# Entry of the first mixture of experts: selection and gather first, the bias sums in the middle of the mixture

## What was changed

- The selection (`sel`) is taken from the comparison that finds the chosen experts, not from the finished weights; ranks, the first selection (`vector_pick`) and the first gather of rows follow it. Weights, flags and counts come after.
- The rows of the first block of 128 are turned back ahead of the second block's router sums, and copied by ScalarE ahead of the exponentials.
- The two halves of the condition's product 5 move: the first into the wait for the second block, the second behind the first gather. Its results are kept in a place of their own (`MRG`), and the gate's broadcasts move to expert 14.
- The bias sums `y0` with the turn of `CMB` move to expert 14, where they are added to `YV`; expert 0's spread starts `YV` by a copy. `B2` is loaded at the entry, behind `B1R`.
- The banks are no longer set to zero.
- The gather is cut into `gather_rows` and `gather_weights`; the second mixture takes its selection one step earlier.

```diff
@@ -217,7 +217,8 @@
     ODT, OST = A(6144, 4, 256), A(7168, 4, 256)
     WR1, SK, SV, WAXo = A(8192, 8, 32), A(9216, 2, 128), A(9472, 2, 128), 9728
     WA, WX = A(WAXo, 4, 128), A(WAXo + 512, 4, 128)
-    B2 = A(8960, 1024, part=(0, 32))
+    B2, CT = A(HT, 1024, part=(32, 64)), A(HT + 1024, 256, part=(32, 64))
+    MRG = [A(GMo + 128 * i, 128) for i in range(2)]
...
@@ -250,7 +251,7 @@
     B1R = A(HT, 2048, part=(0, 32))
     L, E, E2 = A(10000, 2, 32), A(10064, 2, 40), A(10144, 2, 40)
     TOP, NM, SM = A(10224, 2, 8), small[:, 104:106], small[:, 106:108]
-    CT, SEL = A(10256, 256, part=(0, 32)), [A(10512, 2, 32), A(2872, 2, 32)]
+    SEL = [E2[:, :, 0:32], A(2872, 2, 32)]
...
@@ -292,6 +293,7 @@
     wkv = kpn(a["w_mem_kv_2"][0])
 
     LATE = {1: (2, 1), 5: (3, 0), 9: (3, 1)}
+    LATE_BIAS = 14
...
@@ -749,44 +751,64 @@
                 t.e.wait_ge(x.sem, m)
             t.e.nop().then_inc(x.sem, x.n - m)
 
+    def tensor_rows(t, w, tb):
+
+        for g in range(2):
+            b = w.claim("rows", 1, tb, g)
+            for i in range(4):
+                ins = t.e.transpose(b[:, TB(i)], HV[:, 4 * g + i, TB(tb)], ident)
+            pe["rows", 1, tb, g] = t(ins)
+
     def tensor_route(t, w, m, W, n, cap):
         b = w.claim("rt", m)
         t.wait_ge((s_rt, s_r2)[m - 1], got["rt", m])
         name = ("h2", "h4")[m - 1]
         t.wait_ge(s_dve, dve[name, 0])
         pe["rt", m, 0] = w.sums(b[:, 0:n], [(HV[:, k, TB(0)], W[:, k, :]) for k in range(8)])
+        if m == 1:
+            tensor_rows(t, w, 0)
         tensor_turned(t, w, name, 1, XS)
+        if m == 1:
+            tensor_ada(t, w, 5, 0)
         t.wait_ge(s_dve, dve[name, 1])
         pe["rt", m, 1] = w.sums(b[:, 64:64 + n], [(HV[:, k, TB(1)], W[:, k, :]) for k in range(8)])
-        for k in range(0, 8, 2):
-            b = w.claim("rows", m, k)
-            for i in range(2):
-                for tb in range(2):
-                    ins = t.e.transpose(b[:, TB(2 * tb + i)], HV[:, k + i, TB(tb)], ident)
-            pe["rows", m, k] = t(ins)
         if m == 1:
-            tensor_ada(t, w, 5, 1)
+            tensor_rows(t, w, 1)
+        else:
+            for k in range(0, 8, 2):
+                b = w.claim("rows", m, k)
+                for i in range(2):
+                    for tb in range(2):
+                        ins = t.e.transpose(b[:, TB(2 * tb + i)], HV[:, k + i, TB(tb)], ident)
+                pe["rows", m, k] = t(ins)
         t.wait_ge(s_dve, dve["sel", m])
-        b = w.claim("rk", m)
+        b = w.claim("rk", m, lane=(7,))
         t.wait_ge(s_c2, 16)
         s0, s1 = (SEL[m - 1][:, tb, :] for tb in range(2))
         w.sums(b[:, 0:32], [(upper, s0)])
         w.sums(b[:, 32:64], [(upper, s1), (ones, s0)])
         pe["rk", m] = w.sums(b[:, 64:96], [(ones, s0), (ones, s1)])
 
-    def gather(t, w, m, u, lane):
+    def gather_weights(t, w, m, u, lane):
         b = w.claim("swt", m, u, lane=lane)
         t.wait_ge(s_dve, dve["sel", m, u])
         for i in range(2 if m == 1 else 1):
             for tb in range(2):
                 ins = t.e.transpose(b[:, TB(2 * i + tb)], (SWB, SWB2)[m - 1][:, i, tb, :], ident)
         pe["swt", m, u] = t(ins)
+
+    def gather_rows(t, w, m, u, lane):
+        t.wait_ge(s_dve, dve["pick", m, u])
         t.wait_ge(s_act, act["rows", m])
         for h in range(2):
             b = w.claim("hg", m, u, h, lane=lane)
             for k in range(4):
                 pe["hg", m, u, h, k] = w.sums(b[:, TB(k)], [(XNV[:, tb, TB(4 * h + k)], (SB, SB2)[m - 1][u % 2][:, tb, :])
                                                            for tb in range(2)])
+
+    def gather(t, w, m, u, lane):
+        gather_weights(t, w, m, u, lane)
+        gather_rows(t, w, m, u, lane)
 
     def spread(t, w, m, u, lane):
...
@@ -798,22 +820,10 @@
 
     def tensor_moe1(t, w):
         e = t.e
-        tensor_ada(t, w, 5, 0)
         tensor_route(t, w, 1, WR1, 32, 128)
-        b = w.claim("ct")
-        t.wait_ge(s_dve, dve["cmb", 1])
-        for tb in range(2):
-            ins = e.transpose(b[0:32, TB(tb)], CMB[:, tb, :], ident)
-        pe["ct"] = t(ins)
-        tensor_ada_out(t, w, 5, 0)
-        t.wait_ge(s_dve, dve["ct"])
-        t.wait_ge(s_b2, 16)
-        for tb in range(2):
-            for h in range(2):
-                b = w.claim("y0", tb, h)
-                pe["y0", tb, h] = w.sums(b[:, :], [(CT[:, TB(tb)], B2[:, HALF(h)])])
-        tensor_ada_out(t, w, 5, 1)
-        t.wait_ge(s_dve, dve["banks"])
+        gather_rows(t, w, 1, 0, TL1)
+        gather_weights(t, w, 1, 0, TL1)
+        tensor_ada(t, w, 5, 1)
         t.wait_ge(s_dve, dve["flag", 1])
         t.wait_ge(s_b1, 16)
 
@@ -833,8 +843,22 @@
             either(t, z, count, 64, second_half)
             psp["all", u] = z.n
 
+        def biases():
+
+            for h in range(2):
+                tensor_ada_out(t, w, 5, h, TL1)
+            b = w.claim("ct", lane=TL1)
+            for tb in range(2):
+                ins = e.transpose(b[0:32, TB(tb)], CMB[:, tb, :], ident)
+            pe["ct"] = t(ins)
+            t.wait_ge(s_dve, dve["ct"])
+            t.wait_ge(s_b2, 16)
+            for tb in range(2):
+                for h in range(2):
+                    b = w.claim("y0", tb, h, lane=TL1)
+                    pe["y0", tb, h] = w.sums(b[:, :], [(CT[:, TB(tb)], B2[:, HALF(h)])])
+
         counts = [e.value_load(flag(0))]
-        gather(t, w, 1, 0, TL1)
         for u in range(NE):
             HG, AT_ = HGB[u % 2], ATB[u % 2]
             pick = ident[0:32, u:u + 1].to_broadcast([32, 32])
@@ -906,6 +930,8 @@
             px["l1", u] = x.n
             if u > 0:
                 spread1(u - 1, counts[u - 1])
+            if u == LATE_BIAS:
+                biases()
             pe["at", u, 0] = t(turn_act(0, (0,)))
             if u + 1 < NE:
...
@@ -1646,34 +1672,42 @@
         dve["mg", blk] = v.n
 
     def vector_ranks(v, m, cap):
-        v(v.own.tensor_scalar(SEL[m - 1], CMB, 0.0, None, ALU.not_equal))
-        dve["sel", m] = v.n
-        if m == 1:
-            vector_ada(v, 5, 1)
         v.wait_ge(s_pe, pe["rk", m])
         b = ps("rk", m)
         rk = b[:, 0:64].rearrange("p (b n) -> p b n", b=2)
-        v(v.own.tensor_scalar(CO_, rk, float(cap), None, ALU.is_ge))
-        v(v.own.tensor_tensor(CO_, CO_, CMB, ALU.mult))
         v(v.own.scalar_tensor_tensor(out=RK, in0=rk, scalar=1.0, in1=SEL[m - 1], op0=ALU.add, op1=ALU.mult))
         v(v.own.tensor_scalar(RK, RK, -1.0, None, ALU.add))
+        v.wait_ge(s_c2, 16)
+        vector_pick(v, m, 0)
+        vector_select(v, m, 0)
         if m == 1:
             v(v.own.tensor_copy(CNI.bitcast(I32), b[:, 64:96]))
         F = FLG[m - 1]
         v(v.own.tensor_reduce(F[:, 0:1], b[:, 64:96], AX, ALU.max))
-        read["rk", m] = v.mark()
         v(v.own.tensor_scalar(F[:, 1:2], F[:, 0:1], float(cap), None, ALU.is_gt))
         dve["flag", m] = v(v.own.tensor_copy(F[:, 0:1].bitcast(I32), F[:, 1:2]))
-
-    def vector_select(v, m, u):
+        v(v.own.tensor_scalar(CO_, rk, float(cap), None, ALU.is_ge))
+        read["rk", m] = v.mark()
+        v(v.own.tensor_tensor(CO_, CO_, CMB, ALU.mult))
+
+    def vector_pick(v, m, u):
+
         if u > 1:
             v.wait_ge(s_pe, pe["hg", m, u - 2, 1, 3])
+        if m == 1:
+            k = v(v.own.tensor_tensor(SB[u % 2], bc(iota, 1, [128, 2, 128]),
+                                      RK[:, :, u:u + 1].to_broadcast([128, 2, 128]), ALU.is_equal))
+        else:
+            S = SB2[u % 2].rearrange("p b (x s) -> p b x s", x=4)
+            k = v(v.own.tensor_tensor(S, iota[:, 0:32].unsqueeze(1).unsqueeze(1).to_broadcast([128, 2, 4, 32]),
+                                      RK[:, :, 4 * u:4 * u + 4].unsqueeze(3).to_broadcast([128, 2, 4, 32]),
+                                      ALU.is_equal))
+        dve["pick", m, u] = k
+
+    def vector_select(v, m, u):
...
@@ -1719,8 +1754,8 @@
                 v.e.nop().then_inc(s_dve, v.n - n)
 
     def vector_moe1(v):
+        features_block(v, "h2", 1, A2, mod[:, 1, 0:8])
         vector_ada(v, 5, 0)
-        features_block(v, "h2", 1, A2, mod[:, 1, 0:8])
         v(v.own.memset(E, LOW))
         v.wait_ge(s_pe, pe["rt", 1, 1])
...
@@ -1733,32 +1768,32 @@
         v(v.own.memset(TOP[:, :, 4:8], LOW))
         for tb in range(2):
             v(v.own.match_replace(E2[:, tb, :], TOP[:, tb, :], E[:, tb, :], LOW))
-        v(v.own.tensor_tensor(E2, E2, E, ALU.not_equal))
+        dve["sel", 1] = v(v.own.tensor_tensor(E2, E2, E, ALU.not_equal))
         v.wait_ge(s_act, act["cmb", 1])
         v(v.own.tensor_tensor(CMB, CMB, E2[:, :, 0:32], ALU.mult))
         v(v.own.tensor_reduce(SM, CMB, AX, ALU.add))
         v(v.own.reciprocal(SM, SM))
         dve["cmb", 1] = v(v.own.tensor_tensor(CMB, CMB, bc(SM, 2, [128, 2, 32]), ALU.mult))
         vector_ranks(v, 1, 128)
-        v.wait_ge(s_c2, 16)
-        vector_select(v, 1, 0)
-        v.wait_ge(s_pe, pe["ct"])
```

(94 more changed lines are left out.)

## The computation

```python
def moe_ffn(h):                       # cut to what matters
    logits = h @ w_router + b_router            # 256 x 32
    top, idx = top_k(logits, 4)
    gate = softmax(top)
    for each row and each chosen expert e:
        z = h @ w1[e] + b1[e]                   # 2048 columns: pairs (glu, linear)
        glu, lin = min(z[0::2], 7), clip(z[1::2], -7, 7)
        a = glu * sigmoid(1.702 * glu) * (lin + 1)
        y += gate * (a @ w2[e] + b2[e])
x = x + g_f * moe_ffn(rms_norm(x, norm_ffn) * (1 + sc_f) + sh_f)
```

## The kernel as it stood

| | |
|---|---|
| time, median of 3 runs (lowest to highest) | 2220.59 us (2220.07 to 2225.47) |
| span of the profiled execution, first to last instruction | 2217.9 us |
| mean granted TensorE clock over the span (share of full) | 0.923 |
| PE, DVE, ACT busy over the span | 83%, 36%, 23% |
| 380 to 400 us: PE busy, DMA share, granted clock | 13.64 of 20 us, 0.77, 0.74 |
| 400 to 420 us: PE busy, DMA share, granted clock | 15.46 of 20 us, 0.09, 0.57 |
| 420 to 440 us: PE busy, DMA share, granted clock | 20.00 of 20 us, 0.49, 1.00 |

### Profiler output for the unedited kernel

How to read it: one execution, slowest core, us unless ns; L and a number is a source line. 1 busy time by engine, 2 the same in 40 slices (tenths; PEclk the granted TensorE clock), 3 DMA queues, 4 the chain that set the end, 5 groups by cost and what they waited for, 6 DMA issues and landing times. The chain is left out here.

```text
span 2217.9 us, 28446 instructions
## 1 busy us (share of the span) xinstructions
PE 1836.4 (83%) x11560; PEld 837.1 (38%) x11560; DVE 799.1 (36%) x1601; ACT 506.5 (23%) x1028; POOL 77.1 (3%) x96
## 2 busy tenths in 40 slices
PE   6899999899999988789987898599889855655566
PEld 3655544533443333333332343255544522222221
DVE  2224333334343344343443444478782200000001
ACT  2022311223233133331333323322400200000000
POOL 0000000000000000000000000075000000000000
PEclk9999999799999999989998999799999888777887
DMA  8744349498899799999999999633129299999998
GB/s 284 275 154 169 125 157 349 161 424 357 328 424 372 283 424 422 423 424 392 423 422 424 423 424 423 242 119 125 48 80 377 76 413 426 429 427 427 428 428 336
DMA packets 114821, 713.56 MB, mean 322 GB/s; under 512 B 16799, under 2 KB 21102, under 8 KB 69006
## 3 DMA queue, kind: packets, MB, share of 16 engines
q1 hardware_dynamic: 106208, 704.98, 78.0%
q10 hardware_dynamic: 8398, 5.47, 0.8%
HBM read 709.35 MB, written 1.07 MB: 320 GB/s over the span
## 5 line engine op out<-in xcount | busy, mean ns | idle before, releaser
L854 PE MATMUL ps<-ring,ar 128*32 128x512 f32 x3072 | 373.0, 626 | 59.4 <-DMA ring<-in_w 44.6
L472 PE MATMUL ps<-ar 128*128 128x128 f32 (+5 forms) x1742 | 353.2, 359 | 28.6 <-PEq L750 7.5
L479 PE MATMUL ps<-ring,ar 128*32 128x512 f32 x1152 | 200.0, 713 | 151.9 <-DMA ring<-in_w_gate 79.3
L472 PEld LDWEIGHTS ps<-ar 128*128 128x128 f32 (+2 forms) x1742 | 233.5, 200 | 151.9 <-issue 104.9
L472 PE MATMUL ps<-ring,ar 128*128 128x512 f32 (+2 forms) x592 | 247.2, 577 | 5.0 <-ACT ar L2208 2.6
L854 PEld LDWEIGHTS ps<-ring,ar 128*32 128x32 f32 x3072 | 97.3, 113 | 330.0 <-issue 257.9
L1771 DVE TENSOR_SCALAR ar<-ps 128x256 f32<-128x256 f32 x128 | 54.3, 424 | 433.9 <-PE ps L854 424.6
L866 PE MATMUL ps<-ring,ar 128*32 128x512 f32 x1536 | 175.1, 602 | 0.0
L587 PE MATMUL ps<-ring,ar 128*128 128x512 f32 x384 | 171.7, 598 | 0.0
L472 PEld LDWEIGHTS ps<-ring,ar 128*128 128x128 f32 x592 | 112.5, 191 | 132.9 <-issue 126.4
L2329 ACT ACTIVATE ar<-ps 64x512 f32<-64x512 f32 x256 | 151.5, 592 | 46.5 <-PE ps L866 32.4
(11 more groups left out here) (399 smaller groups left out, 1389.6 us busy)
## 6 DMA issues: line engine op xcount, KB each, us to landing
ring<-in_w SPq DMA_DIRECT2D x192, 2048.0 KB, 20.9
ring<-in_w_gate SPq DMA_DIRECT2D x26, 2048.0 KB, 26.6
ring<-in_w_up SPq DMA_DIRECT2D x24, 2048.0 KB, 26.3
ring<-in_w_down SPq DMA_DIRECT2D x22, 2048.0 KB, 24.1
ring<-in_w_in SPq DMA_DIRECT2D x21, 2048.0 KB, 8.0
ring<-in_w_ada SPq DMA_DIRECT2D x12, 2048.0 KB, 8.7
ar<-in_w_up SPq DMA_DIRECT2D x8, 2048.0 KB, 25.6
ar<-in_w_gate SPq DMA_DIRECT2D x6, 2048.0 KB, 23.5
```

Of the source, the lines that this page charges most:

```text
L472: ins = self.t.e.matmul(o, l, r, start=(i == 0), stop=(i == len(pairs) - 1))
L479: ins = self.t.e.matmul(b[32 * i:32 * i + 32, :], l, r, start=(k == 0), stop=(k == len(steps) - 1))
L854: ins = e.matmul(b[32 * s:32 * s + 32, :], HG[:, 2 * c + r, 32 * n:32 * n + 32], W[:, r, HALF(s)], start=False, stop=(c == 3 and r == 1))
```

## Expected

At the first mixture's entry only a chain was taken to bound the kernel, with the weight ring full and transfers still. 2220.6 - 17 (entry) + 1 (expert 14) was put at 2204.5 us, range 2199 to 2212.

## On the chip

New time over old: 0.9943, so faster.

The changed kernel takes 2210.74 us (median of 4 runs, 2209.54 to 2211.14) against 2222.19 us of the kernel before on the same chip (its three runs of the table ahead and one more): a ratio of 0.9943, 95% interval 0.9928 to 0.9957, and 11.5 us between the medians. The profiled execution has a span of 2209.1 us against 2217.9.

The account below looks back on a forecast made before the run.

Parts of the forecast that it names:

- The chain of the entry: Entry of the first mixture, from the selection at 391.38 us: first expert starts near 403 instead of 419.95, 17 us earlier.
- the ranks: Entry, on TensorE: the ranks' sums come right behind the selection, take 1.30 us and end near 392.8 us.
- the gather: Entry, after the first pick: fetching rows starts at 393.8 us and takes 5.3 us at worst, as before.
- the turn of the weights: Entry, right behind the gather: the turns of the weights take 1.1 us.
- the late product: Entry, behind the turns of the weights: the late modulation product takes 2.2 us, ending at 402.4 us.
- the gap of 0.7: Entry, between 402.4 us and the first expert: an idle 0.7 us, so the expert starts near 403.
- The transfers lose what the chain loses: Entry, weight ring full and transfers still (share 0.09, 400 to 420 us): no slot comes free before, so they lose equally.
- The bias sums moved to expert 14 are absorbed: Expert 14, near 850 us: moved work costs TensorE 8 to 10 us, mostly absorbed while transfers are busy; 1 us charged.
- A lead won at the entry arrives at the end: Entry to end of kernel: the whole 17 us won at the entry was subtracted from the final time.

## Review

### Why the prediction was right in direction and too high in size

The main cause of the gain: the chain ahead of the first expert got 17.6 us shorter (402.36 against 419.95 us), and the transfers, which stood still with a full ring of weight slots, started as much earlier (100 MB at 457.0 against 474.6 us). The time fell by 11.5 us, from 2222.19 to 2210.74; 16 had been forecast, to 2204.5 (17 off the entry and 1 back at expert 14; the terms add up to 2204.6). The time lies within the stated 2199 to 2212, near its slow end, and nothing in the prediction foresaw what put it there.

**The chain of the entry: right.** The first expert was forecast at 403 us. The single terms were off and cancelled: the ranks took 2.35 us where 1.30 was taken (the granted clock was at half, the lower of its two levels, from 388 to 398 us), the gather 5.29 as taken, the turn of the weights 0.60 instead of 1.1, the late product 1.95 instead of 2.2, and the gap of 0.7 ahead of the expert wasn't there. That they cancelled was luck; that the chain is this sum was not. With the sums, copies and memsets moved and the old order kept, the first expert started at 406.68: so three quarters of the 17.6 us, 13.3, are work taken off the path, and 4.3 the order.

**The transfers lose what the chain loses: right.** At 100 MB of the ring's transfers their lead, the time by which they are ahead of the kernel before, is 17.6 us, that of the first expert.

**The bias sums moved to expert 14 are absorbed: in the main, not to the microsecond.** 1 us had been charged for 8 to 10 us of TensorE's time. Without them the kernel took 2211.08 us, with a ratio to before of 0.9946 against 0.9943 with them; the intervals leave room for a cost of up to 5 us. In the stretch around them the transfers are busy 1.01, and their lead is 11.9 us on either side (at 205 and at 310 MB). TensorE's own lead, taken at the first clip of an expert, fell there from 11.3 us at expert 14 to 5.0 at expert 15, and came back to 9.9 by expert 18. With the same sums, but the experts' code put back to its old place, it went from 13.1 to 12.9, and to 14.5 at expert 16, so the sums alone need not cost it anything; why it fell in the one and not in the other was not traced.

**A lead won at the entry arrives at the end: the term that was mis-sized.** The sum took the whole 17 us to the end; of the 17.6 that were won, the profiled executions have 9.0 left at 700 MB of transfers. In the first ten experts TensorE sets the pace again and again, and there 5.7 us of the transfers' lead went (17.6 at 100 MB, 11.9 at 205). Two things make it up. TensorE's gaps at run-time branches and behind them, of more than 1 us and not ended by any data, are 1.52 + 2.27 + 3.08 + 2.39 = 9.3 us in the changed kernel up to expert 8, and 1.44 + 2.38 + 1.08 = 4.9 us in the kernel before, which has instead one wait of 1.60 us for VectorE that the changed kernel lacks. And the granted clock was at its lower level for 3.4 us twice in the changed kernel (at 456 and 582 us, behind the gaps that end at 454.56 and 581.66), which costs half of 6.8 us, and not at all in the kernel before between its first expert and 796 us. 4.4 less 1.6, and 3.4, make 6.2 us, near the 5.7.

**Why the gaps grew: the place of the code, shown by moving it.** The change takes 51 instructions out of TensorE's program ahead of the experts, so the experts' branches lie elsewhere in the packets of 16,384 bytes that the instruction queue brings. With 51 instructions put back in front, and nothing else, the changed kernel took 2206.37 us (six runs from 2203.0 to 2208.7, where 12 runs of the changed program lie between 2208.4 and 2216.6, and the kernel before took 2222.2 to 2224.4 us beside them), a ratio to before of 0.9923, and up to expert 13 its gaps were those of the kernel before, within about 0.2 us. The kernel before, with its code moved to the changed kernel's place, got the changed kernel's gaps. So did the kernel with the sums moved and the old order kept, whose code lies within two instructions of that place: the new order of work isn't what makes them. So the change is worth about 17 us (1 - 0.9923 of 2224; 14 to 20 by the interval), as the sum's 16 said, and some 4 to 6 of them were lost to a side effect that no line of the diff names. The place is not the whole of the loss: with the code put back, the lead still went from 15.7 us at 100 MB to 13.2 at 205, and then stood (13.6 at 700 MB, where the changed kernel has 9.0). The Trainium skill, Runtime: NRT & Kernel Launch, Instruction fetch mechanics, states that a taken branch to a page that isn't there forces a fetch before execution goes on; the traces agree, with a packet of the instruction queue that lands 1.7 us ahead of the end of a gap of 2.39 us at a branch, and likewise ahead of every other such gap. It calls the cost of crossing such a block mostly hidden; here a gap of 3.08 us amid the products of one line, where the profile shows neither a branch nor data as its end, was not.

What stays open: the last 2.9 us of lead that the changed kernel loses between 310 and 700 MB (11.9 to 9.0) are not traced one by one. About 1.8 of them go by 400 MB, after TensorE, whose lead was down to 9.9 us by then, sets the pace again near 1020 us; most of the rest goes by 500 MB, at the end of the mixture or behind it. The profiled execution of the kernel before is also a quick one (span 2217.9 us, some 1.8 us less than its time; its runs lie between 2219.9 and 2227.8), so leads against it read some 2.5 to 4.7 us lower than the medians do. That the fetch alone makes the gap, without the load of the transfers beside it, was not tried.

### What to carry to other kernels

Where a ring of weights is full and waits for a chain of small steps, every microsecond off that chain reaches the transfers; count the chain from the rows, and move work that nothing needs yet into a stretch that the transfers bound. Before a gain that must pass through a stretch bound by TensorE with run-time branches is booked in full, allow for some microseconds that move with the place of the code: list the gaps put down to branches or to "issue" in both traces, and when they lie elsewhere, shift the program by a few dozen instructions before the edit is blamed. Padding has to do something to stay in the program, and it takes time of its own (0.15 us an instruction here): it belongs where the engine waits anyway, and no more of it than that wait holds.

### What the runs showed of the hardware

- TensorE stands still at run-time branches and shortly behind them: 142 gaps of 1.0 to 5.5 us in eight traces (4.58 us the longest in the changed kernel, 5.49 with the old order kept), each ending 1.2 to 1.8 us after a packet of the instruction queue has landed. Most of them stay at the same places from execution to execution, and they go to other experts when the code is moved by 51 instructions.
- That shift alone is worth about 0.2% of the time here (ratios 0.9943 and 0.9923 to the same kernel).
- An instruction that only adds to a semaphore took TensorE about 0.15 us: the 51 added to the changed kernel start one after another from 0.82 to 8.47 us, and 105 ahead of the second product make a gap of 16.04 us. 100 of them at the start delayed the first product only from 7.93 to 16.21 us, since it had waited for a load until 7.93 anyway.
